# Cached-row attention and the first head pair of the prompt's windows in one stretch; keys of both halves first; first cache chunks loaded during the last projection unit

## The diff under test

Three things move, and the buffers with them. In the list `chunks` the keys of both halves now come before the values of both. SP no longer waits for the end of the projection: in the last unit PE raises `s_hk` after each of the slices k = 0 to 6, and chunk n is loaded after slice n into columns 1024n to 1024n+1023 of `RA`, which the slices up to n alone have read. On PE, DVE and ACT `attend("sw")` and `prompt_windows` give way to `windows` and `cached_rows`: scores of half 0, scores of half 1 with the turning of half 0's exponentials amid them, and then the values of both halves with the nine score steps and the two maxima of pair 0 between their parts. The ring has 7 buffers (CB) in place of 8, and the exponentials of the halves have two buffers. Memory attention (`sx`) keeps its order.

```diff
-        kvw = cut(RA, 0, 8, 4, GW)
-        ktw = cut(RA, 8192, 6, 2, 512)
-        pS = cut(RA, 14336, WINW)
+        CB = 7
+        kvw = cut(RA, 0, CB, 4, GW)
+        ktw = cut(RA, 7168, 6, 2, 512)
+        pS = [cut(RA, 13312, WINW), cut(RA, 18176, WINW)]
...
-        chunks = [(kind, hf, kv, x, bs) for kind in ("sw", "sx") for hf in range(2) for kv in range(2)
+        halves = [("sw", hf, kv) for kv in range(2) for hf in range(2)] + [("sx", hf, kv) for hf in range(2) for kv in range(2)]
+        chunks = [(kind, hf, kv, x, bs) for kind, hf, kv in halves
...
-            sp.wait_ge(s_lin, unit_no[first[-1]] + 1)
             for n, (_, hf, kv, x, bs) in enumerate(chunks[0:NWC]):
-                if n >= 8:
-                    chunk_free(sp, n - 8)
+                if n < CB:
+                    sp.wait_ge(s_hk, n + 1)
+                else:
+                    chunk_free(sp, n - CB)
...
-                if n == 3:
+                if n == 6:
+                    sp.wait_ge(s_lin, unit_no[first[-1]] + 1)
                     sp.wait_ge(s_tmo, 16)
                     sp.dma_start(Ts, sample_bias).then_inc(s_tml, 16)
...
+                    if key == first[-1] and k < len(high) - 1:
+                        last.then_inc(s_hk, 1)
...
             def part_scores(u, x):
                 if u >= 1 and x == 0:
-                    pe.wait_ge(s_p, u)
+                    pe.wait_ge(s_Sr if kind == "sw" else s_p, u)
...
             def sample_scores(u):
-                if u >= 1:
+                if kind == "sx":
                     pe.wait_ge(s_oe, u)
...
                 for j, i in enumerate(mine):
                     turn_chunk(i)
+                    if u and j in (6, 8):
+                        pe.wait_ge(s_p, 1)
+                        pe.wait_ge(s_ktv, i)
+                        for q in range(j - 6, j - 4):
+                            turn_quad(0, q)
+                        for q in range(2):
+                            pe.wait_ge(s_pe[q], (j - 6) // 2 + 1)
...
-            def prompt_windows():
-                pe.wait_ge(s_oe, 2)
-                for s in range(NW):
+            def windows():
+
+                for u in range(2):
+                    sample_scores(u)
+                quads_in(0)
+                part_values(0, 0)
+                part_values(0, 1)
+                pe.wait_ge(s_Sr, 2)
+                tile_scores(0, 0)
+                tile_scores(0, 1)
+                part_values(0, 2)
+                for s in range(2, 5):
                     tile_scores(0, s)
+                part_values(0, 3)
+                new_values()
+                tile_scores(0, 5)
+                turn_output(0)
+                turn_quads(1)
+                tile_scores(0, 6)
+                quads_in(1)
+                pe.wait_ge(s_oe, 1)
+                part_values(1, 0)
+                tile_scores(0, 7)
+                tile_scores(0, 8)
                 for e in range(2):
+                    part_values(1, 1 + e)
                     turn_maximum(0, e)
+                part_values(1, 3)
+                new_values()
                 for e in range(2):
                     spread_maximum(0, e)
+                turn_output(1)
                 pe.wait_ge(s_wx, 6)
                 for s in range(NW):
                     tile_scores(1, s)
...
+            def cached_rows():
+                half = sum(1 for n in k_chunks if chunks[n][0:2] == ("sw", 0))
+                for i in range(2 * half):
+                    turned_keys(i)
+                    if i == half + 2:
+                        probabilities(0)
+                    if i in (half + 6, half + 8):
+                        for j in range(i - half - 6, i - half - 4):
+                            quad_evacuate(act, nc.scalar.copy, 0, j)
+                probabilities(1)
+                for j in range(len(quads(1))):
+                    quad_evacuate(act, nc.scalar.copy, 1, j)
```

More of the change, by code:

```diff
@@ L504, in hybrid_decoder_kernel @@
         s_qk = sem("sample_queries_ready")
-        s_kv = [sem(f"cache_chunk_landed{i}") for i in range(8)]
+        s_kv = [sem(f"cache_chunk_landed{i}") for i in range(CB)]
         s_ktm = sem("cache_keys_multiplied")
@@ L1182, in sample_values, with part_values, new_values @@
                     pe.wait_ge(s_pe[q % 2], q // 2 + 1)
-                if u >= 2:
-                    pe.wait_ge(s_oe, u - 1)
+            def part_values(u, x):
+                kind, hf = sm[u]
                 pts = PTs if kind == "sw" else PTx
[L1186 to L1193, removed]
-                                             pts[:, x, r * P + 32 * b:r * P + 32 * b + 32], v, start=(x == 0 and r == 0),
-                                             stop=(kind == "sx" and r == n - 1), skip_group_check=True)
-                    last.then_inc(s_vu, 1)
-                for g in range(3 if kind == "sw" else 0):
+                n = SPARTS[kind][x][1]
+                mine = [c for c in range(len(chunks)) if chunks[c][0:2] == (kind, hf) and chunks[c][2:4] == (1, x)]
+                for c in mine:
+                    kv_wait(pe, c)
+                for r in range(n):
+                    for b in range(4):
+                        v = chunk_buf(mine[0])[:, b, :] if n == 1 else chunk_buf(mine[b])[:, r, :]
+                        last = pe.matmul(psum[32 * b:32 * b + 32, 3072:3072 + GW],
+                                         pts[:, x, r * P + 32 * b:r * P + 32 * b + 32], v, start=(x == 0 and r == 0),
+                                         stop=(kind == "sx" and r == n - 1), skip_group_check=True)
+                last.then_inc(s_vu, 1)
+            def new_values():
+                for g in range(3):
                     for b in range(4):
@@ L1205, in sample_values, with attend_memory @@
                     at = 3072 + GW + c * P
[L1206 removed]
+                    last = pe.transpose(psum[:, at:at + P], (oW if sm[u][0] == "sw" else oX)[:, c * P:(c + 1) * P], ident[:, :])
                 last.then_inc(s_owt, 1)
[L1209 to L1211 removed]
+            def attend_memory():
+                for u, (kind, _) in enumerate(sm):
+                    if kind == "sx":
                         sample_scores(u)
[L1213 removed]
+                        turn_quads(u)
+                        quads_in(u)
+                        pe.wait_ge(s_oe, u - 1)
+                        part_values(u, 0)
+                        pe.drain().then_inc(s_o, 1)
+                        turn_output(u)
             def tile_scores(pr, s):
@@ L2087, in reciprocal, with scale_output @@
                 link(nc.vector.reciprocal(rz[:, u:u + 1], Zs[:, u:u + 1]))
-            def sample_unit(u):
-                scores(u)
-                reciprocal(u)
-                for j in range(len(quads(u))):
-                    quad_out(u, j)
+            def scale_output(u):
                 dve.wait_ge(s_o, u + 1)
@@ L2109, in sample_unit, with attend_memory @@
                 last.then_inc(s_oe, 1)
-            def attend(kind):
+            def attend_memory():
                 for u, k in enumerate(sm):
-                    if k[0] == kind:
-                        sample_unit(u)
+                    if k[0] == "sx":
+                        scores(u)
+                        reciprocal(u)
+                        for j in range(len(quads(u))):
+                            quad_out(u, j)
+                        scale_output(u)
+                        place_output(u)
             def tile_bias(pr, s):
@@ L2280, in _ @@
             dve.wait_ge(s_tml, 16)
-            attend("sw")
-            prompt_windows()
+            windows()
             dve.wait_ge(s_qkl, 32)
```

104 lines of the change are left out of this document (63 added, 41 removed).

## What the kernel has to compute

```
for g, (window, dil) in enumerate(((128, 1), (512, 4), (2048, 16))):
    s = einsum(q, keys at distances 0, dil, ..., window) * 64 ** -0.5 + rel_bias
    s = where(valid, s, -1e30)
    lse = logsumexp(s);  p = exp(s - lse);  out_g = einsum(p, values)
o = sum_g softmax_g(lse_g) * out_g
```

## Baseline

| what | value |
|---|---|
| median of 3 runs | 2470.8 us (2470.77, 2470.8, 2472.56) |
| the profiled execution, its own time | 2473.49 us |
| its span in the profile | 2471.5 us |
| PE busy | 2248.5 us, 91% |
| DVE, ACT busy | 904.8 us (37%), 648.7 us (26%) |
| data moved | 274.61 MB, 111 GB/s over the span |
| chain that ended last | PE 77%, DVE 9%, ACT 7%, issue 3%, DMA 3% |

### One profiled run, no edit

How to read it: one execution, slowest core, us unless ns; L and a number is a source line. 1 busy time by engine, 2 the same in 40 slices (tenths; PEclk the granted TensorE clock), 3 DMA queues, 4 the chain that set the end, 5 groups by cost and what they waited for, 6 DMA issues and landing times.

```text
span 2471.5 us, 32586 instructions
## 1 busy us (share of the span) xinstructions
PE 2248.5 (91%) x13604; PEld 1827.1 (74%) x13604; DVE 904.8 (37%) x1270; ACT 648.7 (26%) x1016; POOL 103.8 (4%) x188
## 2 busy tenths in 40 slices
PE   7999999999675789898889999679999999999998
PEld 6999999999544644444445676349889888988896
DVE  6130021111119335444454321463443444344436
ACT  5211111111321245454451112342111111111113
POOL 3110010011200000000000000000000000000000
PEclk9999999999887789999999999799999999999999
DMA  6877752121761445555543402201111111111101
GB/s 214 274 237 257 255 191 70 43 65 40 271 224 75 135 127 154 165 145 150 158 145 138 158 18 85 69 1 43 51 45 42 34 52 42 44 34 52 43 26 73
DMA packets 146132, 274.61 MB, mean 111 GB/s; under 512 B 10921, under 2 KB 83394, under 8 KB 145218
## 3 DMA queue, kind: packets, MB, share of 16 engines
q1 hardware_dynamic: 129874, 181.50, 23.1%
q10 hardware_dynamic: 2656, 46.80, 5.7%
q0 software_dynamic: 13456, 44.23, 4.9%
HBM read 244.72 MB, written 73.77 MB: 129 GB/s over the span
## 4 chain that ended last, share of the span: by engine, by line
PE 77%; DVE 9%; ACT 7%; issue 3%; DMA 3%; PEldq 0%; SPq 0%; PEld 0%; ACTq 0%; DVEq 0%
PE psum L1631 13%; PE psum L1003 12%; PE psum L1007 12%; PE psum L1005 12%; PE psum L984 5%; PE psum L1461 2%; PE psum L1416 2%; PE psum L1524 1%; PE psum L1308 1%; PE psum L1310 1%; PE psum L1309 1%; PE psum L1381 1%; PE psum L1429 1%; PE psum L1483 1%; PE psum L1051 1%
## 5 line engine op out<-in xcount | busy, mean ns | idle before, releaser
L1003 PE MATMUL psum<-h0H,w0H 128*128 128x368 f32 (+1 forms) x1080 | 239.0, 330 | 0.6 <-DVE w0L L2201 0.6
L1007 PE MATMUL psum<-h0H,w0L 128*128 128x368 f32 (+1 forms) x1080 | 237.1, 328 | 0.0
L1005 PE MATMUL psum<-h0L,w0H 128*128 128x368 f32 (+1 forms) x1080 | 237.0, 328 | 0.0
L2562 DVE TENSOR_TENSOR xt<-psum,xt 128x1024 f32<-128x1024 f32 x144 | 174.6, 1221 | 138.5 <-PE psum L1631 138.5
L1631 PE MATMUL psum<-wH,hidH 128*128 128x512 f32 (+1 forms) x576 | 179.5, 393 | 11.4 <-DVE xt L2562 11.4
L1007 PEld LDWEIGHTS psum<-h0H,w0L 128*128 128x128 f32 x1080 | 185.6, 188 | 0.0
L1005 PEld LDWEIGHTS psum<-h0L,w0H 128*128 128x128 f32 x1080 | 185.6, 188 | 0.0
L1003 PEld LDWEIGHTS psum<-h0H,w0H 128*128 128x128 f32 x1080 | 184.5, 188 | 0.9 <-DVE w0L L2201 0.9
L1631 PE MATMUL psum<-wH,hidL 128*128 128x512 f32 (+1 forms) x576 | 177.7, 390 | 0.0
L1631 PE MATMUL psum<-wL,hidH 128*128 128x512 f32 (+1 forms) x576 | 177.5, 389 | 0.0
L1005 PE MATMUL psum<-hTL,wH 128*128 128x368 f32 x744 | 163.3, 328 | 0.0
(11 more groups left out here) (309 smaller groups left out, 3135.4 us busy)
## 6 DMA issues: line engine op xcount, KB each, us to landing
RA<-in_cache_sb_k SPq DMA_DIRECT2D x128, 256.0 KB, 2.9
RA<-in_cache_sb_v SPq DMA_DIRECT2D x128, 256.0 KB, 3.0
RA<-in_w_in SPq DMA_DIRECT2D x46, 512.0 KB, 5.9
PA<-in_w_up SPq DMA_DIRECT2D x16, 1024.0 KB, 5.2
PA<-in_w_down SPq DMA_DIRECT2D x16, 1024.0 KB, 4.9
out<-in_cache_win_k ACTq DMA_DIRECT2D x8, 2040.0 KB, 9.5
out<-in_cache_win_v ACTq DMA_DIRECT2D x8, 2040.0 KB, 15.3
RA<-in_cache_win_k SPq DMA_DIRECT2D x26, 512.0 KB, 7.8
```

The source lines that it names most:

```text
L1003: pe.matmul(out, wh, rhs_high[:, k, a:b], start=(k == 0), stop=False)
L1005: pe.matmul(out, wh, rhs_low[:, k, a:b], start=False, stop=False)
L1007: last = pe.matmul(out, wl, rhs_high[:, k, a:b], start=False, stop=(k == len(high) - 1))
L2562: nc.vector.tensor_tensor(xt[0:n, t, :], psum[0:n, at:at + 1024], xt[0:n, t, :], ALU.add).then_inc(s_ev, 1)
```

## On the chip

Run time went down by 1.6%.

| | before | changed |
|---|---|---|
| median, us | 2470.78 (2468.15 to 2472.56, 4 runs) | 2432.6 (2431.37 to 2433.19, 4 runs) |
| ratio | | 0.9843, 95% interval 0.983 to 0.9857 |
| profiled execution, its span | 2473.49, 2471.5 | 2432.16, 2430.3 |

The change makes the kernel 38.2 us (1.6%) faster. The forecast was 2439, with 2431 to 2453 as its range. The head of the changed kernel's page shows the same work in less time: PE's busy time falls by 15 us only, its share rises from 91% to 92%, and of the chain that ended last DMA has 1% where it had 3%.

What follows compares the result with a forecast made beforehand. Loads and DVE's window work, needing nothing of one another, stood one behind the other. Walking the new chain put pair 1 at 744.5 instead of 776.2, 32 us earlier: 2470.8 - 32 = 2439 us, range 2431 to 2453.

Steps and rivals of the forecast that it cites:

- First loads: Last projection unit: chunks 0 to 6 land by about 628, before the first key transpose, at no cost to the projection.
- rival C: First seven loads bring nothing, half 0's keys still take 29 us; 25.5 us gained, 2445 us; chance 0.08.
- Keys: Window keys: half 0 ends at 653.1; half 1 takes 27.1 us, including 2.0 for ACT's exponentials, ending at 680.2.
- Round trips: Half 0's values: two waits for a chunk into a freed buffer, 3.9 us each; called the least certain price.
- Part 1 at half clock: Half 0's values after the first load wait: four chunks at half clock, 3.6 us, from 685.9 to 689.5.
- rival B: TensorE at half clock (1.2 GHz) through all values; 12 us more, so 20 gained, 2451 us; chance 0.11.
- The stretch without a load wait: From part 2 of half 0's values at 693.4 to the end of DVE's biases at 713.5: 20.1 us.
- Spreading: Between pair 0's maxima and first subtraction: turning, part 3, new values and spreading at half clock, 7.2 us, ending 733.2.
- Rival A: Full clock throughout: part 1 saves 1.8 us, last values and spreading about 3; 37 us gained, 2434; chance 0.13.
- After pair 1: Everything after pair 1's start keeps its order, waits and length and shifts as a whole, 32 us earlier.
- D: TensorE stays at 1.2 GHz from the first key through pair 1; 11 us slower, 2482 us; chance 0.03.
- E: Load stream as the bound, some 5 us more wait at each later values part; no change, 2471; 0.03 with smaller mishaps.

Runs made afterwards that it cites:

- a0: The changed kernel once more, unaltered, as yardstick for the other runs; 2434.06 us, 0.9841 of before.
- e1: The kernel before with only the early loads added, chunks 0 to 6 loaded slice by slice in the last projection unit; 2465.85 us, 0.9972 of before.
- e2: The changed kernel with its first load waiting for the end of the projection again; 2442.61 us, 0.9875 of before.
- e3: The changed kernel without the weave: all values of both halves come before pair 0's first score step; 2460.32 us, 0.9949 of before.
- e5: The changed kernel with six chunk buffers instead of seven; 2441.35 us, 0.9876 of before.
- e6: The changed kernel with score steps 0 and 1 of pair 0 moved ahead of part 1 of half 0's values; 2434.39 us, 0.9852 of before.
- e4: The changed kernel with nine chunk buffers instead of seven; 2430.66 us, 0.9831 of before.
- e8: The changed kernel with nine buffers and half 1's last values ahead of the second maximum's turning; 2429.8 us, 0.983 of before.

## Afterwards

### Why the prediction was right, and where its sizes were off

| point of the walk | forecast | measured |
|---|---|---|
| half 0's keys end | 653.1 | 653.1 |
| half 1's keys end | 680.2 | 679.6 |
| part 2 of half 0 starts | 693.4 | 693.25 |
| maxima start, end | 713.5, 726.0 | 712.3, 724.9 |
| first subtraction | 733.2 | 729.4 |
| pair 1 starts | 744.5 | 740.5 |

*First loads.* Right: no cost to the projection, and no key wait before 653 that counts (none in the first profile, 0.35 us in a0). The loads are 6.7 to 8.5 us of the gain (e1, e2), which is why rival C, whose forecast had 6.5 less, fell; e2 is its case, and costs 2 us more than it said.

*Keys.* Right. The 2 us for ACT's exponentials ahead of key copies were slightly too much: the stage took 26.4 us, not 27.1.

*Round trips.* The step that I called least certain came out to 0.1 us: 3.85 and 3.88 against 3.9. In part that is luck: 3.9 stood for one load, and in the first wait 0.92 MB moved, nearly two chunks. The estimate by the Trainium skill's figures (DMA: Bandwidth & Descriptors, Anatomy of one DMA), 3.2 us, would have been 0.65 short each time; the measured wait also holds SP's reaction and its issue. Part 1 at half clock was right as well, 3.79 against 3.6. In that place the rule of rival B held: the Trainium skill (TensorE: Matmul & The Clock Gate, HAM oscillation) has matmul groups that are shorter than the load wait before them start low each time. Part 1 did, and so did part 1 in e3 (3.51 us) and e5 (3.94) and part 2 in e6 (3.55), each behind a wait with no other work in it. Part 2 of the changed kernel didn't (1.93 after 3.88 us of waiting for a load). Two score steps lie inside its wait, so PE stood for 2.13 us directly before it; without them, in e6, it stood 5.14. With that rival B fell: the clock is 1.00 in 690 to 712. A shorter standing doesn't settle the clock by itself, though. Part 1 of half 1, beneath DVE's last biases and maxima, stood the same 2.07 and 2.06 us in the two profiles of the changed kernel, and ran at either level; here it lies off the chain (timelines of PE, the first profile and a0):

```profile
712.74 3.62 PE L1207 MATMUL psum<-RA,RO 128*32 128x256 f32 x32 [2.07 <-DMA RA<-in_cache_win_v]
```

```profile
712.29 1.93 PE L1207 MATMUL psum<-RA,RO 128*32 128x256 f32 x32 [2.06 <-DMA RA<-in_cache_win_v]
```

*The stretch without a load wait.* 19.1 us against 20.1.

*Spreading: the term that was mis-sized.* I took 7.2 us from the end of the maxima to the first subtraction, at half clock. It took 4.4. The turning is 1.09, part 3 0.57, the new values 1.43 and the spreading 1.10 us, all at the full clock (725 to 729 shows 1.00). I had read half clock off pair 0 before, where PE has nothing to do during the maxima; now parts 1 and 2 of half 1 lie beneath them, and the last ends at 723.6, 1.3 us before the turning. This is 2.8 of the 4.0 us by which pair 1 started too late in the forecast. Rival A had this as one of its two savings; its other, part 1 at the full clock, didn't come. So the measured time lies at A's 2434 without A's mechanism: half of it came, and the rest are 1.2 us of small terms ahead of pair 1 and 2.5 us that have no place. The text itself said that work now lies beside the maxima, and the term should have been priced by that.

*After pair 1.* Let to shift as a whole, it did so within about 2 us. The remaining 2.5 us between 35.7 at pair 1 and 38.2 in the medians have no place of their own: pair 1's own 1.5 isn't in a0, whose pair 1 is as long as before's, and what is left is the size of the difference between a0 and the first series.

*Rivals.* D needed a low clock through the whole, and the keys run at 0.92 and 1.00. E needed 8 to 9 us in front of every part; in the chain there are two waits, of 3.9.

### What to carry to other kernels

Where loads and another engine's work stand one behind the other and need nothing of one another, put the second into the load waits of the first, piece by piece, and count the waits: each wants its own piece, and a piece moved to an earlier wait (e6) leaves the later one bare. The gain can be more than the overlapped time: here PE, kept busy, also kept its clock (1.00 in 690 to 712, against 0.77 in e3). Price steps at the clock of the order that will be, not of the order that was. When the ring of buffers is short, follow its round trip to the last load, not to the first: one buffer less cost 7 us here, two more gave 2 to 3, and moving score steps into the wait that these left gave some 2 more. Read what a load costs from where PE stands, not from the length of its piece in the chain, and compare profiles from a point where both have done the same work.

### What the runs showed of the hardware that was not expected

- PE's clock at one and the same place differs between executions of the same instructions. Part 1 of half 1 took 3.62 us in one execution of the changed kernel and 1.93 in another, behind the same wait of 2.07 and 2.06 us. On the chain this can cost: part 2 took 1.93 us in e4, behind a wait of 5.91, and 3.59 in e8, behind one of 7.05, and pair 0's maxima came 2.8 us later, so the profile of one execution can mislead by as much.
- The wait for a freed buffer of 512 KB was 3.85 and 3.88 us with seven buffers, 3.92 and 3.99 in e3, but 4.60 and 4.97 in e6 and 4.8 to 4.9 in e5. What sets the longer ones isn't shown.
- Such a wait is neither the bytes of the one chunk nor without bytes. In the first wait of the changed kernel next to nothing moves for 1 us (25 GB/s in 681.4 to 682.4), and then 315 GB/s until 685.4; four loads were asked for together when part 0 freed its buffers, and by the time the first had landed 0.92 MB had moved. How much of the 3.9 us is the one chunk (1.28 us at the rate of the earlier trace rows) and how much its sharing with the next isn't shown.
